# A hybrid attention layer on eight cores: the first two x tiles are projected together, channel tile by channel tile

## The diff under test

Both first x tiles are loaded ahead of all weights; their token sums go to one PSUM bank, and one reciprocal root of four columns serves both. x times the root is computed in four pieces; gain and shift then come in on ScalarE (`modulate`, `first_h_of`), which writes h hi and the full h, and VectorE subtracts. For each channel tile TensorE does own values, then keys of tile 0 and of tile 1; seven eighths of the values of the first block of tile 1 stand ahead of the last channel tile. The forget gate's columns of tile 0 move to the window weights. The units of value and key weights come in turns, in six raw buffers; GpSimd makes their lo parts. c is read from PSUM in the modulation sums; five buffers take w_ada instead of four, one transfer each for scale and shift. All keys are made of three 256-column products that sum in PSUM, two groups of 128 key channels to a bank; ScalarE rounds and VectorE subtracts from PSUM, the ring of key buffers has 3 places of two groups instead of 4 of one.

```diff
-K_RING = 4
+K_RING = 3
...
 def key_products(...)
-                    nc.tensor.matmul(o, wk_hi[:, k, cols], h[:, k, :], start=(k == 0), stop=False)
-                    return nc.tensor.matmul(o[:, 0:PT_], wk_lo[:, k, cols], h[:, k, 0:PT_], start=False, stop=(k == KT - 1))
+                    nc.tensor.matmul(o, wk_hi[:, k, cols], h[:, k, 0:PT_], start=begin, stop=False)
+                    nc.tensor.matmul(o, wk_hi[:, k, cols], h[:, k, PT_:2 * PT_], start=False, stop=False)
+                    return nc.tensor.matmul(o, wk_lo[:, k, cols], h[:, k, 0:PT_], start=False, stop=end)
...
 TensorE
-                token_sums(0)
-                spread(0)
-                for n in range(NP):
-
-                    if n == 0:
-                        own_keys()
-                        values(0, 0, 0)
-                        values(0, 0, 1)
-                        values(0, 1, 0)
-                        token_sums(1)
-                        values(0, 1, 1)
-                        spread(1)
...
+                for n in range(2):
+                    first_token_sums(n)
+                first_spread()
+                for k in range(KT):
+                    if k == KT - 1:
+
+                        pe.wait_ge(ada_used, 2 * KT)
+                        for half in range(2):
+                            value_products(1, 0, half, range(KT - 1))
+                    first_values(k)
+                    for n in (0, 1) if k < KT - 1 else (1, 0):
+                        first_keys(n, k)
+                for half in range(2):
+                    value_products(1, 0, half, (KT - 1,))
+                values(1, 1, 0)
+                values(1, 1, 1)
+                token_sums(2)
+                window(0, 0)
+                spread(2)
+                window(0, 1)
+                window(1, 0)
+                window(1, 1)
+                for n in range(2, NP):
+                    keys(n, 0)
+                    if n + 1 < NP:
+                        token_sums(n + 1)
+                    keys(n, 1)
...
 ScalarE
+                def modulate(k):
+                    act.wait_ge(ada_used, 2 * k + 1)
+                    nc.scalar.activation(gain[:, k:k + 1], ada[:, k:k + 1], ACT.Identity, scale=mod_cols[:, 0, k:k + 1],
+                                         bias=gain_bias[:, k:k + 1]).then_inc(mod_ready, 1)
+                    act.wait_ge(ada_used, 2 * k + 2)
+                    nc.scalar.activation(shift[:, k:k + 1], ada[:, KT + k:KT + k + 1], ACT.Identity, bias=mod_cols[:, 2, k:k + 1]).then_inc(mod_ready, 1)
+                    act.wait_ge(mod_ready, 2 * k + 2)
+
+                def first_h_of(n, k):
+
+                    act.wait_ge(xr_ready, 2 * n + 1 + k // (KT // 2))
+                    x = xt[:, n, k, :]
+                    nc.scalar.activation(h_of(n)[:, k, 0:PT_], x, ACT.Identity, scale=gain[:, k:k + 1], bias=shift[:, k:k + 1])
+                    nc.scalar.activation(x, x, ACT.Identity, scale=gain[:, k:k + 1], bias=shift[:, k:k + 1]).then_inc(h_hi if n else own_h_hi, 1)
...
 VectorE
+                modulation(0, 0)
+                modulation(0, 1)
+                first_token_scale()
+                for n in range(2):
+                    scale_by_rstd(n)
+                for k in range(1, KT):
+                    modulation(k, 0)
+                    for n in range(2):
+                        first_h_lo_of(n, k - 1)
+                    modulation(k, 1)
...
-                    nc.vector.tensor_reduce(k_sum[:, idx % 2, :], src, AX.X, ALU.add).then_inc(k_summed, 1)
+                def k_lo_of(n, pair):
+                    kp = k_number(n, pair)
+                    dv.wait_ge(k_hi_ready, kp + 1)
+                    hi, lo = (part[:, kp % K_RING].rearrange("p c t -> p (c t)") for part in (k_hi, k_lo))
+                    nc.vector.tensor_tensor(lo, ps[:, k_bank(n, pair), :], f32(hi), ALU.subtract).then_inc(k_lo_ready, 1)
...
 SyncE
                 sp.dma_start(c_row[0:1, 0:D], I["c"]).then_inc(c_loaded, 16)
+                load_x(0)
+                sp.dma_start(mod_cols[:], I["mod_cols"]).then_inc(mod_loaded, 16)
+                load_x(1)
                 load_ada(0)
-                load_x(0)
-                sp.dma_start(g_col[:], I["g_col"]).then_inc(g_loaded, 16)
...
+                load_unit(WV[0])
+                load_unit(WK[0])
+                load_ada(1)
+                for j in range(1, len(WV)):
+                    load_ada(2 * j)
+                    load_unit(WV[j])
+                    load_unit(WK[j])
+                    load_ada(2 * j + 1)
```

More of the change, by code:

```diff
@@ L286, in build @@
     no_m = {(x[1], x[2] // 5): n for n, x in enumerate(maxima)}
-    split_units = [u for u in range(UNITS) if u not in WG]
+    first_units = [u for pair in zip(WV, WK) for u in pair]
+    first_no = {u: n for n, u in enumerate(first_units)}
+    split_units = first_units + [u for u in range(WA[0], UNITS) if u not in WG]
     tile_units = range(U_TILE, U_OA)
     hi_no = {u: n for n, u in enumerate(u for u in split_units if u not in tile_units)}
-    LATE_WV = WV[2:]
-    raw_units = [u for u in range(UNITS) if u not in LATE_WV and u not in OWN_RAW]
+    raw_units = [u for u in range(WA[0], UNITS) if u not in OWN_RAW]
     raw_no = {u: n for n, u in enumerate(raw_units)}
-    vector_lo = [u for u in split_units if u in WK or u in WV or u >= U_TILE]
-    pool_lo = [u for u in split_units if u not in WK and u not in WV]
+    vector_lo = [u for u in split_units if u >= U_TILE]
+    pool_lo = [u for u in split_units if u not in first_no]
     vector_lo_no, pool_lo_no = ({u: n for n, u in enumerate(part)} for part in (vector_lo, pool_lo))
@@ L337, in build @@
         h_own = sb("h_own", [P, KT, 2 * PT_], F32R)
[L338 to L342, removed]
+        kva = sb("kva", [P, 4, AW])
+        raw = sb("raw", [P, RAW, 4 * AW])
+        with ExitStack() as start:
+            raw_first = sb("raw_first", [P, RAW, 2 * VF], F32, start)
+        wd_hi = sb("wd_hi", [P, WD, 4 * AW], F32R)
+        wd_lo = sb("wd_lo", [P, WD, 4 * AW], F32R)
+        c_row = sb("c_row", [P, D])
         with ExitStack() as early:
@@ L347, in build @@
             ones = sb("ones", [P, P], F32, early)
+            with ExitStack() as start:
+                ada_c = sb("ada_c", [P, 1, 2, D], F32, start)
             earlier = sb("earlier", [P, P], F32, early)
@@ L372, in build @@
             acc = sb("acc", [P, PT_], F32, first)
-            k_sum = sb("k_sum", [P, 2, PT_], F32, first)
-            k_hi = sb("k_hi", [P, K_RING, PT_], F32R, first)
-            k_lo = sb("k_lo", [P, K_RING, PT_], F32R, first)
+            with ExitStack() as start:
+                ada_a = sb("ada_a", [P, 2, 2, D], F32, start)
+            k_hi = sb("k_hi", [P, K_RING, 2, PT_], F32R, first)
+            k_lo = sb("k_lo", [P, K_RING, 2, PT_], F32R, first)
             v_st = sb("v_st", [P, 2, NH // 2, 4, HD], F32R, first)
@@ L378, in build @@
             with ExitStack() as start:
-                ada_w = sb("ada_w", [P, 4, 2, D + 1], F32, start)
-            h_ring = sb("h_ring", [P, 2, KT, 2 * PT_], F32R, first)
+                squares_1 = sb("squares_1", [P, KT, PT_], F32, start)
+            h_odd = sb("h_odd", [P, KT, 2 * PT_], F32R, first)
+            with ExitStack() as start:
+                ada_b = sb("ada_b", [P, 2, 2, D], F32, start)
+            h_even = sb("h_even", [P, KT, 2 * PT_], F32R, first)
         az_hi = sb("az_hi", [P, 2 * 4, PT_], F32R)
@@ L425, in build @@
         c_placed = sem("c_row_placed")
-        g_loaded = sem("gain_loaded")
+        mod_loaded = sem("modulation_columns_loaded")
+        bias_ready = sem("gain_bias_ready")
+        mod_ready = sem("gain_and_shift_ready")
         small = sem("small_loaded")
         bf_loaded = sem("forget_bias_loaded")
-        ada_loaded = [sem(f"ada_loaded{i}") for i in range(4)]
+        ada_loaded = [[sem(f"ada_{what}_loaded{i}") for what in ("scale", "shift")] for i in range(ADA_SLOTS)]
         ada_used = sem("ada_used")
@@ L433, in build @@
         out_unit_loaded = [sem(f"out_unit_loaded{i}") for i in range(len(OWN_RAW))]
-        late_loaded = [sem(f"late_value_unit_loaded{i}") for i in range(2)]
+        first_loaded = [sem(f"first_unit_loaded{i}") for i in range(len(first_units))]
+        first_lo = sem("first_unit_lo_halves")
         unit_hi = sem("unit_hi")
@@ L530, in build, with squares_done, k_bank, k_number @@
         K_TILES = W // P
-        ONES, EARLY_CONSTS, CONSTS = 3, 14, 15
+        K_PAIRS = K_TILES // 2
+        ONES, EARLY_CONSTS, CONSTS = 3, 13, 14
         SMALL = 6 * 16
         def tile_halves(n):
-            return [slice(0, KT // 2), slice(KT // 2, KT)] if n == 0 else [slice(0, KT)]
-        def k_bank(idx):
-            return (0, 1, 6, 7)[idx] if idx < K_TILES else K_BANK + idx % 2
+            return [slice(0, KT // 2), slice(KT // 2, KT)] if n < 2 else [slice(0, KT)]
+        def squares_done(n):
+            return 2 * (n + 1) if n < 2 else n + 3
```

(280 more changed lines are left out.)

306 lines of the change are left out of this document (119 added, 187 removed).

## The program it belongs to

```python
ada = c @ w_ada[l] + b_ada[l]
shift, scale, gate = jnp.split(ada, 3, axis=-1)
h = rms_norm(x, g_norm[l]) * (1.0 + scale[:, None, :]) + shift[:, None, :]
proj = h @ w_in[l]
qa, ka, va, za, qb, kb, vb, fb, zb, ga, gb = split_cols(proj, IN_SPLITS)
...   # branch a: rotary, window of 128 keys, sinks
log_f = jax.nn.log_sigmoid(fb.astype(jnp.float32) + b_f[l].astype(jnp.float32))
cum = jnp.cumsum(log_f, axis=1)
...   # branch b: 8 heads over all keys, bias from cum
merged = jax.nn.sigmoid(ga) * y_a + jax.nn.sigmoid(gb) * y_b
x = x + gate[:, None, :] * (merged @ w_out[l])
...
return rms_norm(x, g_final)
```

## The kernel as it stood

| | |
|---|---|
| time, median of 3 runs | 503.03 us (502.9 to 506.26) |
| the profiled execution's own time | 502.75 us |
| its span, slowest core (all cores) | 501.0 us (495.6 to 501.0) |
| TensorE busy, of the span | 452.2 us, 90% |
| VectorE busy | 348.1 us, 69% |
| ScalarE busy | 247.2 us, 49% |
| GpSimd busy | 163.2 us, 33% |
| read from and written to device memory | 72.15 MB, 20.07 MB |

### One profiled run, no edit

One profiled execution on the slowest core, in us unless ns is written; L12 is line 12 of the kernel. 1 busy time (PEld: TensorE's weight loads), 2 busy tenths in 40 slices (PEclk: granted clock), 3 DMA queues, 4 the chain that ended last, 5 costly groups with the idle time before them and its releaser, 6 DMA issues. The chain is left out here.

```text
span 501.0 us, 7649 instructions; the slowest of 8 cores (495.6 to 501.0 us)
## 1 busy us (share of the span) xinstructions
PE 452.2 (90%) x2654; PEld 386.1 (77%) x2654; DVE 348.1 (69%) x690; ACT 247.2 (49%) x493; POOL 163.2 (33%) x200
## 2 busy tenths in 40 slices
PE   3565989999999999999979989999998999999993
PEld 1544987999898989898957868888876777777782
DVE  1697687647877777784578554666669999837756
ACT  3322644513332425133274556776678877874432
POOL 3000051101111111104035573568644545246550
PEclk9995899999999999999998999999999999999997
DMA  7977927473464756533365454388766557716902
GB/s 231 325 233 266 313 50 211 106 246 93 126 231 128 231 145 194 150 102 90 95 195 153 156 148 147 102 303 268 261 247 226 198 203 251 306 43 221 325 1 84
DMA packets 47904, 92.72 MB, mean 185 GB/s; under 512 B 5157, under 2 KB 32229, under 8 KB 44518
## 3 DMA queue, kind: packets, MB, share of 16 engines
q1 hardware_dynamic: 47866, 92.24, 57.7%
HBM read 72.15 MB, written 20.07 MB: 184 GB/s over the span
## 5 line engine op out<-in xcount | busy, mean ns | idle before, releaser
L835 POOL TENSOR_TENSOR k_lo<-k_sum,k_hi 128x256 fp32r<-128x256 f32 x32 | 23.3, 738 | 185.9 <-ACT k_hi L1297 167.1
L944 PE MATMUL ps<-h_ring,wk_hi 128*128 128x512 f32 x224 | 79.2, 396 | 2.2 <-DVE k_sum L1536 2.2
L597 POOL TENSOR_TENSOR wd_lo<-raw,wd_hi 128x512 fp32r<-128x512 f32 (+1 forms) x40 | 57.6, 1441 | 71.6 <-ACT wd_hi L1257 59.8
L912 PE MATMUL ps<-wv_hi,h_ring 128*128 128x264 f32 (+1 forms) x224 | 63.7, 285 | 0.0
L913 PE MATMUL ps<-wv_lo,h_ring 128*128 128x264 f32 (+1 forms) x224 | 63.3, 282 | 0.0
L914 PE MATMUL ps<-wv_hi,h_ring 128*128 128x264 f32 (+1 forms) x224 | 63.2, 282 | 0.0
L945 PE MATMUL ps<-h_ring,wk_lo 128*128 128x256 f32 x224 | 62.6, 279 | 0.0
L912 PE MATMUL ps<-wd_hi,h_own 128*128 128x512 f32 (+1 forms) x144 | 57.3, 398 | 5.5 <-POOL wd_lo L597 2.8
L913 PE MATMUL ps<-wd_lo,h_own 128*128 128x512 f32 (+1 forms) x144 | 55.6, 386 | 0.0
L914 PE MATMUL ps<-wd_hi,h_own 128*128 128x512 f32 (+1 forms) x144 | 55.4, 385 | 0.0
L1297 ACT ACTIVATE k_hi<-k_sum 128x256 fp32r<-128x256 f32 x32 | 13.4, 418 | 78.2 <-DVE k_sum L1536 78.2
(11 more groups left out here) (257 smaller groups left out, 1102.4 us busy)
## 6 DMA issues: line engine op xcount, KB each, us to landing
raw<-in_w_units SPq DMA_DIRECT2D x56, 512.0 KB, 4.8
ada_w<-in_ada_t SPq DMA_DIRECT2D x8, 1025.0 KB, 16.4
xt<-in_x_t SPq DMA_DIRECT2D x8, 1024.0 KB, 8.9
v_parts<-v_st SPq DMA_DIRECT2D x16, 512.0 KB, 3.5
kA<-k_parts SPq DMA_DIRECT2D x8, 1024.0 KB
v<-v_parts SPq DMA_DIRECT2D x8, 1024.0 KB, 6.2
k_parts<-k_hi SPq DMA_DIRECT2D x64, 64.0 KB, 2.3
k_parts<-k_lo SPq DMA_DIRECT2D x64, 64.0 KB, 2.2
```

Of the source, the lines that this page charges most:

```text
L597: engine.tensor_tensor(lo[:, cols], raw_of(u)[:, cols], f32(hi[:, cols]), ALU.subtract).then_inc(done, 1)
L835: gp.tensor_tensor(k_lo[:, idx % K_RING, :], k_sum[:, idx % 2, :], f32(k_hi[:, idx % K_RING, :]), ALU.subtract).then_inc(k_lo_ready, 1)
L912: nc.tensor.matmul(o, hi, w_hi, start=begin, stop=False)
L944: nc.tensor.matmul(o, wk_hi[:, k, cols], h[:, k, :], start=(k == 0), stop=False)
```

## Forecast, written ahead of the run

TensorE waits at the start for modulation; own values and second keys fill that wait. Last keys near 66 us plus the remaining work give 87 us against 106: 19 us, less 2 for cold clock, so 486 us (480 to 493).

## Timing with the edit

New time over old: 1.0095, so slower.

| | before | after |
|---|---|---|
| time, median of 9 runs each | 503.46 us | 507.8 us (505.96 to 510.24) |
| ratio to before, 95% interval | | 1.0095 (1.0073 to 1.0117) |
| the profiled execution's own time | 502.75 us | 505.96 us |
| its span, slowest core (all cores) | 501.0 us (495.6 to 501.0) | 504.4 us (500.3 to 504.4) |
| TensorE, VectorE, GpSimd busy | 452.2, 348.1, 163.2 us | 453.5, 318.2, 161.4 us |

The kernel became slower, by 0.95%, where I had forecast 3.4% less; it lies in the class within 1%, to which I had given a chance of 0.03. The ratio and its interval leave out runs in which one die of the chip was disturbed.

The account below looks back on a forecast made before the run.

Parts of the forecast that it names:

- About 3 us of sums and waits: Behind the startup's last keys: about 3 us added to second values (0.7 and 5.8 us) and four windows (11.5 us).
- The last keys end near 66 us: Startup on TensorE: channel tiles of both x tiles at 4.3 to 4.5 us each end near 66 us.
- The first product near 29 us: Kernel start: two tiles of token sums at 6.96 us each, instead of one, put it near 29 us, not 25.
- 3.8 us of TensorE work for a channel tile: Startup: keys of both x tiles and own values, from products of 0.12 us (256 columns) and 0.23 us (512).
- 4.3 to 4.5 us: Startup pace per channel tile: four ScalarE h tiles of 0.51 us, VectorE's lo half and 1.22 us modulation sum, hops, splits.
- Two us for a cold clock at the start: Startup: 2 us taken off the 19 us gain for TensorE's cold clock.
- The rival of the prediction: Start at half clock, 7.7 us per channel tile, key-store waits of some 2 us in six tiles: 512 us; slower-by-over-1% chance 0.03.
- Behind 106 us TensorE sets the pace, so that brings little: Behind 106 us: dropping VectorE's key sums and GpSimd's key lo parts brings little, as TensorE sets the pace.

## Review

### Why the prediction was wrong

The forecast was 486 us (480 to 493), faster by over 1% at 0.94. Measured were 507.8 us, slower by 0.95%.

The main cause: TensorE stands still for 15.5 us, from 87.4 to 102.9 us, ahead of the window products of x tile 1. Three programs in a row make that stop. TensorE needs ScalarE's copy of the first window result; ScalarE comes to that copy only after the squares of x tile 3; and the load of x tile 3 is issued by SyncE only after two value stores and 24 key stores, at 94.97 us, though its buffer was free at 63.7 us. In the kernel before, that load was issued at 78.80 us. With that one load moved ahead of the stores and nothing else changed, the kernel took 498.0 us, ratio 0.9916 to before (0.989 to 0.9942). With ScalarE's copies alone moved ahead it took 501.38 us (0.9981), and with both moves 495.77 us, ratio 0.9855 (0.9823 to 0.9888). So the change with these two orders put right is a gain of 1.45%, and the two orders took more than all of it. Another candidate, the key products of 256 instead of 512 columns, cost only 0.3% when they alone were put into the kernel before (503.89 us, ratio 1.0028).

How ScalarE falls idle with ready copies in its program agrees with the Trainium skill, page "TensorE: Matmul & The Clock Gate", section "Architectural detail: the array is 16× 32×32, not 1× 128×128": there ScalarE and VectorE work strictly first in, first out. The trace agrees: 9.08 us idle, with the copies' operands written at 84 and 87.4 us.

**"About 3 us of sums and waits" behind the last keys: this step failed.** I took the work left after the startup (second values, four windows) and put 3 us of waits on it without following the order of ScalarE's and SyncE's programs, though the full diff showed both. In the changed kernel 35.9 us lie between the end of the last keys of the startup (74.3 us) and the keys of tile 2 (110.2 us). The work that I had counted there is 18.0 us, so the term of 3 us was in fact 17.9: the stop was 15.5 us, and the 48 products of the window behind it took 7.3 us at a clock of 0.76, against 5.7 us without a stop in the kernel with both moves. In that kernel the keys of tile 2 start at 92.4 us, 18.6 us behind the last keys, which leaves 0.6 us for the term.

**"The last keys end near 66 us": 8.3 us early, and 5.0 of them were left out of the sum.** The 37 us from 29 to 66 have room for eight channel tiles, which took 36.7 us, and for nothing else. But the change puts seven eighths of the values of the first block of tile 1 ahead of the last channel tile, and I counted only the last eighth (0.7 us). These products took 5.0 us. They filled no wait either, as the last half of h was written at 63.7 us:

```profile
64.97 0.28 PE L979 MATMUL ps<-wv_hi,h_odd 128*128 128x256 f32 x1
...
70.02 0.40 PE L979 MATMUL ps<-wv_hi,h_own 128*128 128x512 f32 x1
...
74.28 0.28 PE L979 MATMUL ps<-wv_hi,h_odd 128*128 128x256 f32 x1
```

**The first product near 29 us: off by 3.5 us.** It started at 32.5 us. The token sums of two tiles took 13.8 us, as forecast from twice 6.96, and began at 9.8 us instead of 12.2. My 29 us did not follow from that term, as 25 and 6.96 us make 32. What I missed lies on VectorE, which multiplies both x tiles by the root in four pieces and runs another modulation sum before the first lo half of h:

```profile
26.22 4.61 DVE L1650 TENSOR_TENSOR xt<-xt,ps 128x1024 f32<-128x1024 f32 x4 [1.21 <-PE ps L996]
30.76 1.21 DVE L1697 SCALAR_TENSOR_TENSOR ada_b<-ada_b,ps 128x1024 f32<-128x1024 f32 x1
31.90 0.08 DVE L1697 DVE_READ_ACCUMULATOR ada_b<-ada_b,ps 128x1 f32 x1
31.90 0.54 DVE L1655 TENSOR_TENSOR h_own<-xt,h_own 128x256 fp32r<-128x256 f32 x1
```

**3.8 us of TensorE work for a channel tile: mis-sized, without cost.** Six products of 0.23 us and 24 of 0.12 us are 4.3 us by the very durations I used, and the distance of two channel tiles in the trace is 4.27 us (56.42 to 60.69). So TensorE itself set the pace once it was warm. ScalarE's rhythm, from one shift to the next, was 4.49 us on average (33.94 to 60.87 in six steps), as I had estimated, but TensorE was that far behind that it no longer showed. As I had gone by 4.3 to 4.5 us, the total did not suffer.

**Two us for a cold clock at the start: near.** The first channel tile took 6.9 us (32.49 to 39.34), 2.6 us over 4.27. Its products started 0.21 us apart until 38 us, as behind the stop, and from there on they cost what they cost at full clock. That this was the clock is read from these distances alone: the granted clock of the profile says 1.00 there. The rival of the prediction, a start held at half clock (7.7 us for each channel tile) with waits for the shorter ring of key buffers, did not come: no wait of TensorE for keys is left at all behind 110 us, where the kernel before had 2.2 us. The time came out on the slower side in another way. Nor did the rival's price of 512 us follow from its terms: eight channel tiles of 7.7 us in place of the forecast 37 us put the windows' end at 112 us, 6 behind before, and with 12 us of waits that is 521.

**"Behind 106 us TensorE sets the pace, so that brings little": held.** I had expected little of the dropped sums of the keys. From the keys of tile 2 to the last key rounding the changed kernel is 1.3 us shorter than before (130.1 against 131.4), from there to the end 0.4 us longer (264.1 against 263.7). With the 4.3 us at the start of these keys (110.2 against 105.9) the sum is 3.4 us, the difference of the two spans.

The kernel with both moves is still some 10 us above the forecast (0.9855 of 503.46 is 496.2 us). About 3.4 of them lie at the start of the keys of tile 2, 92.4 us where the forecast had 87 and 2 for the cold clock. Another 7.5 lie in a second stop, 4.1 us for x tile 4, with the half clock behind it; the 1.3 us above come off.

### What to carry to other kernels

When work is pulled ahead, the point where it ends is the new place to look at: follow each operand that TensorE needs next through the in-order program of the engine that makes it, and through the transfer queue ahead of that engine, and write down the latest start of each. A load whose buffer is free belongs ahead of stores that wait for results, above all of many small ones: here one load of 1 MB, with its buffer free at 63.7 us, was issued at 94.97 us, and the issue of 24 stores took the last 16.3 us of that. Small copies that free a PSUM bank belong ahead of work that waits for a load: moved alone, they took the kernel from 507.8 to 501.38 us.

### What the runs showed of the hardware

A stop costs more than its length, and the longest did not cost most beyond it. In the kernel with both moves 4.1 us of waits went with 7.5 us lost, and in the one with only the copies moved 7.7 us of waits with 11.1 us lost, so 3.4 us more each time: behind the stop the granted clock was 0.50 for 6.6 and 7.0 us. Behind the 15.5 us stop of the changed kernel the products started 0.21 us apart instead of 0.12 for 3.4 us only, and the window took 1.6 us more than without a stop.

Issuing a store of 64 KB took SyncE about 0.63 us; 24 of them, one after another, took 16.3 us. The Trainium skill, page "DMA: Bandwidth & Descriptors", section "Issuing engines are not separate DMA queues", calls the sequencer's time to start a transfer usually small beside the transfer. By these rows it is not small for such stores: 0.63 us to issue against a median of 2.3 us to landing, and the issues do not overlap.
